# The last eight modulation half blocks weighed and summed on VectorE beside the output projections

### Which function is being tuned?

```python
mod = jax.nn.silu(c) @ w_mod[l] + b_mod[l]
sh1, sc1, gt1, sh2, sc2, gt2 = jnp.split(mod[:, None, :], N_MOD, axis=-1)
mod_c = jax.nn.silu(c_ctx) @ w_mod[l] + b_mod[l]
csh1, csc1, cgt1, csh2, csc2, cgt2 = jnp.split(mod_c, N_MOD, axis=-1)
h_lat = modulate(x, norm1_g[l], sh1, sc1)          # rmsnorm(x, g) * (1 + scale) + shift
h_ctx = modulate(ctx, norm1_g[l], csh1, csc1)
o_lat, o_ctx = token_mixer(h_lat, h_ctx, ...)
x = x + gt1 * o_lat
x = x + gt2 * conv_ffn(modulate(x, norm2_g[l], sh2, sc2), ...)
...
def merge_branches(p, y_ssd, y_att, w_o_ssd, w_o_att, w_out):
    gates = jax.nn.sigmoid(p[..., G0:D_IN])
    g_ssd, g_att = gates[..., :D_MODEL], gates[..., D_MODEL:]
    return (g_ssd * (y_ssd @ w_o_ssd) + g_att * (y_att @ w_o_att)) @ w_out
```

### Which lines change?

Half blocks 4 to 11 leave the scan and up stages. Each of their 32 pieces is loaded into one of three buffers by ScalarE's DMA queue. VectorE multiplies each half piece by the per-partition scalar of the vector and adds it to what stands in PSUM bank 7 (two instructions of 128 x 512 a piece); the last one writes `weighed` in SBUF. Once per half block TensorE sums over the 128 partitions with a matrix of ones (`modsum`, four matmuls), and `modt`, `modsel`, `modout` follow as before. Seven pieces stand beside `oa`, seventeen beside `os`, eight beside `wout`. `z_mod_steps` becomes `z_steps`, so the merge weights of the `mod` steps leave the scan.

```diff
@@ -199,12 +199,14 @@
 
-def z_mod_steps(g, j, k):
-
-    z, m = z_steps(g), lambda j: [(SHARE["mod"], [("mod", j, n)]) for n in range(4)]
-    a, b, t = m(j), m(k), lambda j: [(0.1, [("modt", j)])]
-    sel = lambda j: [(0.1, [("modsel", j)]), (0.0, [("modout", j)])]
-    return (z[:1] + a[:2] + z[1:3] + a[2:] + t(j) + z[3:6] + sel(j) + b[:2] + z[6:9] + b[2:] + t(k) + z[9:11] + sel(k) + z[11:])
+def weighted_mods():
+
+    out, late = [], []
+    for j in range(4, 12):
+        for n in range(4):
+            out.append([("mod", j, n)] + (late.pop(0) if late else []))
+        late += [[("modsum", j), ("modt", j)], [("modsel", j), ("modout", j)]]
+    return out, [s for t in late for s in t]
 
@@ -342,9 +344,9 @@
     o += [("load", 0), ("load", 1)] + merge(ssd_states(0), x[:n]) + merge(ssd_chunks(0), x[n:])
-    o += merge(ssd_states(1), z_mod_steps(0, 4, 5)) + merge(ssd_chunks(1), xbc_steps(2))
-    o += merge(ssd_states(2), z_mod_steps(1, 6, 7)) + merge(ssd_chunks(2), xbc_steps(3))
-    o += merge(ssd_states(3), z_mod_steps(2, 8, 9)) + merge(ssd_chunks(3), kv_steps())
+    o += merge(ssd_states(1), z_steps(0)) + merge(ssd_chunks(1), xbc_steps(2))
+    o += merge(ssd_states(2), z_steps(1)) + merge(ssd_chunks(2), xbc_steps(3))
+    o += merge(ssd_states(3), z_steps(2)) + merge(ssd_chunks(3), kv_steps())
     z = [s for _, t in z_steps(3) for s in t]
@@ -352,21 +354,19 @@
     o += [("fence", "att"), ("gate", 15)] + [("qpair", k) for k in range(8)] + [("gateout", 15), ("reload",)]
+    mods, end = weighted_mods()
     for m in range(8):
-        o += [("oa", m), ("ypair", 2 * m), ("ypair", 2 * m + 1)]
+        o += (mods.pop(0) if m else []) + [("oa", m), ("ypair", 2 * m), ("ypair", 2 * m + 1)]
     mem = [[("memsq", k) for k in range(8)], [("total", "mem")], [("rms", "mem")]] + [[("memh", k), ("memh", k + 1)] for k in range(0, 8, 2)]
 ...
     for m in range(8):
-        o += [("os", m)] + {0: mem[0], 2: mem[1], 3: [("root", "mem")], 4: mem[2], 5: mem[3] + mem[4], 6: mem[5] + mem[6]}.get(m, [])
+        o += mods.pop(0) + mods.pop(0) + (mods.pop(0) if m == 7 else []) + [("os", m)] + {0: mem[0], 2: mem[1], 3: [("root", "mem")], 4: mem[2], 5: mem[3] + mem[4], 6: mem[5] + mem[6]}.get(m, [])
     for m in range(8):
-        o += [("sums", "x1", m - 1)] * (m > 0) + [("wout", m)]
-    o += [("memout",), ("fence", "mix"), ("root", "x1"), ("mk", 0), ("total", "x1"), ("mk", 1), ("rms", "x1"), ("mk", 2), ("h2", 0), ("mk", 3), ("h2", 1)]
+        o += mods.pop(0) + [("sums", "x1", m - 1)] * (m > 0) + [("wout", m)]
+    o += end[:2] + [("memout",), ("fence", "mix"), ("root", "x1"), ("mk", 0), ("total", "x1"), ("mk", 1), ("modsel", 11), ("modout", 11), ("rms", "x1"), ("mk", 2), ("h2", 0), ("mk", 3), ("h2", 1)]
     o += sum(([("h2", k)] * (k > 1) + [("duo", ("up", 0), ("up", 22), k)] for k in range(8)), []) + [("mkout", m) for m in range(4)]
-    mods = []
-    for j in (10, 11):
-        mods += [[("mod", j, n)] for n in range(3)] + [[("mod", j, 3), ("modt", j)], [("modsel", j), ("modout", j)]]
     for m in range(22):
-        o += [("up", m)] + (mods.pop(0) if m >= 4 and mods else []) + [("up", 22 + m)] + (mods.pop(0) if m >= 4 and mods else []) + [("act", m)]
+        o += [("up", m), ("up", 22 + m), ("act", m)]
     o += sum(([("sums", "x2", m - 1)] * (m > 0) + [("down", m)] + [("memin",)] * (m == 1) for m in range(8)), [])
@@ -427,7 +427,7 @@
     if s[0] == "mod":
-        return [] if s[1] < 4 else [(("w_mod", s[1:], 0, 1024), 1024, False)]
+        return []
     if s[0] == "mv":
@@ -615,6 +616,7 @@
         mrow, mrow2 = sbuf("mrow", [P, 128], 203), sbuf("mrow2", [P, 128], 219)
+        weighed, modr = sbuf("weighed", [P, 2, 512], 154), sbuf("modr", [P, 3, 1024], 158)
         xw = sbuf("xw", [P, 2, 512], 204)
@@ -962,29 +964,35 @@
                         last.then_inc(*gemm_done.mark(*[("gemm", use)] * half, *[("used", p)] * (c == 1)))
+                elif k == "mod" and s[1] >= 4:
+                    if s[1:] == (4, 0):
+                        bank(("weighing",), (7,))
+                elif k == "modsum":
+                    j = s[1]
+                    b = bank(("mod", j), ring_of_gemms[0])
+                    PE.wait_ge(at("weighed", j))
+                    for q in range(4):
+                        last = e.matmul(ps[32 * q:32 * q + 32, b, 0:128], ones[:, 0:32], weighed[:, j % 2, q * 128:q * 128 + 128],
+                                        start=True, stop=True, tile_position=(0, 32 * q))
+                    last.then_inc(*mod_done.mark(("modulation", j)))
                 elif k == "mod":
 ...
                     _, j, n = s
-                    b = bank(("mod", j), (3, 4) if j < 4 else ring_of_gemms[0]) if n == 0 else bank_of(("mod", j))
+                    b = bank(("mod", j), (3, 4)) if n == 0 else bank_of(("mod", j))
                     PE.wait_ge(at("silu c"))
-                    if j < 4:
-                        w, used = mod_piece(j, n)[1], []
-                        PE.wait_ge(at("modulation landed", j, n))
-                    else:
-                        p = plan.first[s]
-                        w, used = raww[:, p % RAWS, :], [p]
-                        PE.wait_ge(at("landed", p))
+                    w = mod_piece(j, n)[1]
+                    PE.wait_ge(at("modulation landed", j, n))
                     for kk in (0, 1):
 ...
                                             start=(n == 0 and kk == 0), stop=(n == 3 and kk == 1), tile_position=(0, 32 * q))
-                    last.then_inc(*mod_done.mark(*[("raw free", x) for x in used], *[("modulation", j)] * (n == 3)))
+                    last.then_inc(*mod_done.mark(*[("modulation", j)] * (n == 3)))
                 elif k == "modsel":
 ...
                     PE.wait_ge(at("modulation rows", j))
-                    e.matmul(ps[:, b, 128:136].rearrange("p (q s) -> p q s", s=2), (mrow if j < 10 else mrow2)[:, :],
+                    e.matmul(ps[:, b, 128:136].rearrange("p (q s) -> p q s", s=2), (mrow if j < 4 else mrow2)[:, :],
                              ident.rearrange("p (q r) -> p q r", r=32)[:, :, 0:2], start=True, stop=True).then_inc(
@@ -1329,6 +1337,14 @@
 
+            def load_piece(p):
+                j, n = 4 + p // 4, p % 4
+                if p >= 3:
+                    ACTE.wait_ge(at("piece weighed", p - 3))
+                else:
+                    ACTE.wait_ge(at("pair", "qp", 2 * p + 2) + at("pair", "qp", 2 * p + 3))
+                e.dma_start(modr[:, p % 3, :], A["w_mod"][j, n, :, 0:1024]).then_inc(*modr_in[p % 3].mark(("piece landed", p)))
+
             for t, s in enumerate(plan.order):
@@ -1340,12 +1356,18 @@
                         square("in", j, xin[:, j, :])
+                elif k == "oa" and s[1] < 2:
+                    load_piece(s[1] + 1)
+                elif k == "mod" and s[1] >= 4:
+                    p = 4 * s[1] - 16 + s[2]
+                    if 1 <= p < 30:
+                        load_piece(p + 2)
                 elif k == "modt":
 ...
                     ACTE.wait_ge(at("modulation", j))
-                    if j != 2:
-                        ACTE.wait_ge(at("modulation turned", {0: 2, 3: 0, 1: 3, 4: 1}.get(j, j - 1)))
-                    e.copy((mrow if j < 10 else mrow2)[:, :], ps[:, bank_of(("mod", j)), 0:128]).then_inc(*a_step.mark(("modulation rows", j)))
+                    if j not in (2, 4):
+                        ACTE.wait_ge(at("modulation turned", {0: 2, 3: 0, 1: 3}.get(j, j - 1)))
+                    e.copy((mrow if j < 4 else mrow2)[:, :], ps[:, bank_of(("mod", j)), 0:128]).then_inc(*a_step.mark(("modulation rows", j)))
                 elif k == "h1":
@@ -1535,6 +1557,7 @@
                         e.dma_start(yraw[:, 4 * i:4 * i + 4, :], A["ysc"][:, 4 * i:4 * i + 4, :]).then_inc(*y_back[i].mark(("y back", i)))
+                    load_piece(0)
                 elif k == "qpair":
@@ -2006,6 +2029,30 @@
                             *v_made.mark(("free", "sq1", ("in", j)), *[("free", "sq1", ("in", 0))] * (j == 1), *[("squares", "in")] * (j == 7)))
+                elif k == "mod" and s[1] >= 4:
+                    _, j, n = s
+                    p = 4 * j - 16 + n
+                    DVE.wait_ge(at("piece landed", p))
+                    for kk in (0, 1):
+                        i = 2 * n + kk
+                        x, c = modr[:, p % 3, kk * 512:kk * 512 + 512], cs_[:, 2 * i:2 * i + 1]
+                        so_far = ps[:, 7, :]
+                        if i == 0:
+                            if j > 4:
+                                DVE.wait_ge(at("weighed", j - 1))
+                            e.tensor_scalar(so_far, x, c, None, ALU.mult).then_inc(*v_step.mark())
+                        elif i < 7:
+                            after_last()
+                            e.scalar_tensor_tensor(out=so_far, in0=x, scalar=c, in1=so_far, op0=ALU.mult, op1=ALU.add).then_inc(
+                                *v_step.mark(*[("piece weighed", p)] * kk))
```

(16 more changed lines are left out.)

### What did one profiled run look like?

The page is one execution under the profiler, slowest core; times in us unless marked ns, Lnnn a source line. Parts: engine busy times, 40 slices in busy tenths (PEclk is TensorE's granted clock), DMA queues, the critical chain, the costliest instruction groups (busy, mean ns, idle before and its releaser), DMA issues.

```text
span 2080.9 us, 28706 instructions
## 1 busy us (share of the span) xinstructions
PE 1978.5 (95%) x11502; PEld 1613.8 (78%) x11502; DVE 1060.2 (51%) x1715; ACT 923.1 (44%) x1825; POOL 813.4 (39%) x452
## 2 busy tenths in 40 slices
PE   6989999989999999999999999999899989999997
PEld 4867786869777777888778888877677777788886
DVE  5577867775666656334454431147754565611112
ACT  3475747574455544223434432235544443522222
POOL 1212212222433315564344444443653450654443
PEclk9999999999999999999999999999999999999999
DMA  7244545453321215324242233353122213323231
GB/s 294 74 155 157 187 153 184 153 202 132 118 66 51 61 41 202 112 96 157 81 172 91 92 104 134 100 172 101 54 65 76 81 51 93 140 91 102 93 102 61
DMA packets 91604, 241.93 MB, mean 116 GB/s; under 512 B 28112, under 2 KB 31312, under 8 KB 90064
## 3 DMA queue, kind: packets, MB, share of 16 engines
q1 hardware_dynamic: 88064, 231.46, 33.4%
q10 hardware_dynamic: 3408, 8.65, 1.1%
HBM read 222.61 MB, written 14.29 MB: 114 GB/s over the span
## 4 chain that ended last, share of the span: by engine, by line
PE 76%; DVE 10%; ACT 5%; POOL 3%; issue 2%; DMA 2%; SPq 1%; ACTq 0%; DVEq 0%; POOLq 0%
PE ps L830 20%; PE ps L831 19%; PE ps L832 19%; PE ps L1092 2%; PE ps L1167 1%; PE ps L1154 1%; ACT stt__97 L1438 1%; POOL wlo L2612 1%; PE ps L1142 1%; PE ps L887 1%; DMA modwc<-in_w_mod 1%; DVE ec L2135 1%; PE ps L1069 1%; PE ps L888 1%; PE ps L889 1%
## 5 line engine op out<-in xcount | busy, mean ns | idle before, releaser
L2612 POOL TENSOR_TENSOR wlo<-raww,whi 128x1024 fp32r<-128x1024 f32 (+3 forms) x251 | 587.5, 2346 | 920.7 <-ACT whi L1291 909.1
L1291 ACT CAST whi<-raww 128x1024 fp32r<-128x1024 f32 (+2 forms) x284 | 285.0, 1006 | 203.4 <-PE ps L832 161.9
L830 PE MATMUL ps<-hT_h,whi 128*128 128x512 f32 (+1 forms) x688 | 259.4, 377 | 2.3 <-POOL wlo L2612 0.8
L831 PE MATMUL ps<-hT_l,whi 128*128 128x512 f32 (+1 forms) x688 | 251.6, 366 | 0.0
L832 PE MATMUL ps<-hT_h,wlo 128*128 128x512 f32 (+1 forms) x688 | 251.2, 365 | 0.0
L830 PE MATMUL ps<-H_h,whi 128*128 128x512 f32 x480 | 190.9, 398 | 3.5 <-ACT Pf L1326 3.5
L831 PE MATMUL ps<-H_l,whi 128*128 128x512 f32 x480 | 188.0, 392 | 0.0
L832 PE MATMUL ps<-H_h,wlo 128*128 128x512 f32 x480 | 187.8, 391 | 0.0
L1891 DVE SCALAR_TENSOR_TENSOR gt<-gt,ps 128x512 f32<-128x512 f32 x40 | 27.5, 687 | 247.9 <-PE ps L832 247.9
L830 PEld LDWEIGHTS ps<-hT_h,whi 128*128 128x128 f32 x688 | 130.7, 190 | 27.7 <-issue 5.6
L831 PEld LDWEIGHTS ps<-hT_l,whi 128*128 128x128 f32 x688 | 130.6, 190 | 22.0 <-issue 2.2
(11 more groups left out here) (535 smaller groups left out, 4472.4 us busy)
## 6 DMA issues: line engine op xcount, KB each, us to landing
ec<-csd SPq DMA_DIRECT2D x32, 1024.0 KB, 8.0
raww<-in_w_up SPq DMA_DIRECT2D x44, 512.0 KB, 3.7
raww<-in_w_mod SPq DMA_DIRECT2D x32, 512.0 KB, 3.9
raww<-in_w_xbc SPq DMA_DIRECT2D x24, 512.0 KB, 5.5
raww<-in_w_gl SPq DMA_DIRECT2D x24, 512.0 KB, 3.5
raww<-in_w_z SPq DMA_DIRECT2D x16, 512.0 KB, 5.6
raww<-in_w_g SPq DMA_DIRECT2D x16, 512.0 KB, 3.6
raww<-in_w_os SPq DMA_DIRECT2D x16, 512.0 KB, 3.6
```

What stands on the lines that cost most here:

```text
L830: e.matmul(o, whi[:, i, c], hi(k)[:, t0:t1], start=(k == 0), stop=False)
L831: e.matmul(o, whi[:, i, c], lo(k)[:, t0:t1], start=False, stop=False)
L1291: e.copy(o, x.rearrange("p (k c) -> p k c", c=64) if p == plan.first["dt", 0] else x).then_inc(*w_high.mark(("high", p)))
L2612: e.tensor_tensor(o, x, h.bitcast(F32), ALU.subtract).then_inc(*p_wlow.mark(("split", p), ("raw free", p)))
```

### What were the times without the change?

| what | value |
|---|---|
| time, median of 3 runs | 2082.89 us (2082.32 to 2084.29) |
| span of the profiled execution | 2080.9 us |
| TensorE busy (PE) | 1978.5 us, 95% |
| VectorE busy (DVE) | 1060.2 us, 51% |
| ScalarE busy (ACT) | 923.1 us, 44% |
| GpSimd busy (POOL) | 813.4 us, 39% |
| share of the chain that ended last | PE 76%, DVE 10%, ACT 5%, POOL 3% |
| DVE `gt<-gt,ps` 128x512, one SBUF and one PSUM input, mean | 687 ns |
| DMA | 241.93 MB, mean 116 GB/s |

### What happened to the run time?

New time over old: 1.0149, so slower.

The changed kernel takes 2115.14 us (median of 4 runs, 2112.88 to 2116.20); beside it the kernel before took 2082.66 us. The ratio is 1.0149, with a 95% interval of 1.0136 to 1.0161: 32 us slower, where 2072.5 us and a range of 2063 to 2084 us had been forecast.

What follows compares the result with a forecast made beforehand. The prediction took TensorE to bound the kernel where the change acts. Gains of 5.2 us (up stage) and 7.7 us (scan) minus 2.6 us (sums) made 10.3 us, so 2072.5 us, range 2063 to 2084 us.

Steps and rivals of the forecast that it cites:

- so they cost nothing: Beside the projections: VectorE's 64 added instructions, some 44 us at 687 ns each, run where it is busy 2.7 to 15.6 us of 20.
- the prediction had 2.6 us more: On a full TensorE: eight added sums of four matmuls, half of 0.645 us each, cost 2.6 us in all.
- Three buffers cover the loads: Beside the projections: with three buffers the loading of the pieces was to add no time.
- 5.2 us were forecast: Up stage: it has no gaps, so the 5.2 us of TensorE time its pieces took come back whole.
- 7.7 us were forecast: Scan: half of the 15.5 us that its pieces cost TensorE comes back, 7.7 us.
- the rival: Scan: three rounds of states become VectorE-bound, each losing 5 us more than freed; about 2095 us; slower by over 0.2% given 0.14.
- gaps would open again: Scan: the pieces also filled gaps; TensorE already waited 9.2 us for VectorE's scaled inputs, so only half comes back.
- 10.3 us forecast: Whole kernel: total gain, 5.2 us from the up stage plus 7.7 us from the scan minus 2.6 us for the sums.

### Why was the prediction wrong?

**The main cost was a wait that the prediction left out.** It said that VectorE's 64 instructions run beside projections where VectorE is mostly idle, "so they cost nothing". They were priced by how full VectorE is, and not by when each ends. TensorE needs their result once per half block, and for half blocks 5 to 8 the sum stood right behind VectorE's last piece with no projection between. VectorE does that piece only after it has taken the last projection out of PSUM, which it can't begin before TensorE has ended it. So TensorE waited for work that could only start once TensorE stopped: four times, for 3.7, 7.2, 7.3 and 5.5 us, 23.8 us in all. The stage of the projections, from the first load for `oa` to that for `up`, took 46.3 us more, where the prediction had 2.6 us more. With the sums reading a half block that was ready long ago, and every instruction and place kept, the kernel took 2082.6 us instead of 2115.1 us. With the sums moved behind one more projection it took 2092.1 us. The wait is the main cause: taken away in these two ways it gave back 32.6 and 23 us of the 32 us lost; the second way made a new wait of 4.2 us for ScalarE's copy, with clock lost behind it.

**The waits also cost clock.** TensorE's granted clock was 1.00 through the projections before the change. After it, the 20 us stretches with such a wait in them, or right behind one, show 0.83 to 0.96, and the mean over the stage was 0.94, 17 us of clock. With the wait alone taken away, the 20 us stretches from 860 to 940 us, which had shown 0.83 to 0.90, all had 1.00. So the price of a 7 us wait was more than 7 us: 32.6 us came back for waits of 23.8 us. The Trainium skill, on the page "TensorE: Matmul & The Clock Gate", section "HAM oscillation — how this bites in real kernels", describes waits inside a matmul loop that make the clock fall again each time round; by that rule the trace agrees, since a 20 us stretch below 1.00 holds or follows each wait.

**How long a wait was went by what VectorE had to do between.** The first, of 3.7 us, held the step that takes the projection out, the low parts of two blocks of the scan output and the two weighing instructions. The third, of 7.3 us, also held the root for another norm, a step of which is GpSimd's: VectorE sat idle 2.4 us for it. The fourth, of 5.5 us, held four instructions on the memory (1.65 us). In the second, of 7.2 us, two VectorE instructions behind the projection took 1.93 and 2.71 us, while GpSimd made two low parts for 5.1 us; in the third and the fourth wait, with GpSimd idle beside them, the same two took 0.69 us each. ScalarE, held at the load of a piece until VectorE had weighed an earlier one, had begun the high parts late (idle for 4.5 us), so GpSimd's work fell on VectorE's. Moving the sums and the first load didn't change that: there the two instructions took 1.60 and 2.74 us at the same projection, again beside two low parts, but no sum of TensorE waited for them. The Trainium skill, "SBUF — State Buffer", section "Who interferes with whom", states that a VectorE instruction with two SBUF inputs contends with a GpSimd instruction that reads SBUF; these two have two SBUF inputs each, and the trace agrees as far as these few cases go. No run isolated it.

**"Three buffers cover the loads" failed at the first piece.** Its load stood behind 4 MB on the same queue and landed after 19.9 us, against a median of 4.3 us. With that load alone put first the kernel took 2109.5 us, 5.7 us less, although the second piece's load then took 18.7 us. For the later pieces the buffers covered VectorE, but not ScalarE, which issues the loads: it was held for a free buffer eight times, 27.8 us in all.

**The sums were mis-sized a little.** Estimated at 2.6 us for eight, they took 4.1 us in the changed kernel, part of it at the lower clock, and 3.4 us with the sums later and the first load ahead. The turns (`modsel`), which the prediction left out, moved from the scan and the up stage into the full stage too: 2.1 us there.

**The gains were there, and larger than said.** The up stage gave back 7.3 us where 5.2 us were forecast (the turns and copies went along). The scan gave 10.5 us where 7.7 us were forecast, so the rival, that rounds of scan states would become bound by VectorE, did not come about. The scan gave back less than the 15.5 us that its pieces had cost, as the prediction said, but not for its reason, that gaps would open again. TensorE's idle time between 190 us and the first load of the gate weights hardly grew (15.6 us in 318.4 before, 16.3 us in 307.7 after). What was lost is clock, whose mean over that stretch fell from 0.99 to 0.97, about 6 us. Why it fell there was not tried.

**A part that the change doesn't touch moved as well.** From the down projection to the end the same instructions took 5.3 us longer, at 0.97 instead of 0.98 granted clock. With the sums later and the first load ahead they took 3.2 us longer than before. What makes the clock fall more often there stays open.

**What the best arrangement brought.** With the sums apart, the first load ahead and one turn later the kernel took 2080.2 us, 0.9975 (0.9963 to 0.9988) of the kernel before, about half of the 10.3 us forecast. In its profiled execution (2078.5 us) the time to the first load for `oa` is 9.5 us shorter than before and the up stage 6.9 us shorter, together more than the 12.9 us forecast for them. But the projections are 10.6 us longer instead of 2.6 us (2.4 us more idle time, 3.0 us of sums and 1.7 us of turns up to the first load for `up`, and a clock of 0.99), and the rest behind the up stage is 3.4 us longer at a lower clock.

### What carries over to other kernels?

When work moves to an idle engine, ask where its result goes back. If TensorE takes it in at a step, and the other engine's last instruction stands behind the evacuation of the product that TensorE has just ended, TensorE stops for the whole of that chain; put at least one full product between the last instruction and the step that waits for it, and the same between that step and the next one that needs another engine's answer to it. A free engine makes the work cheap only if the hand-over has slack in both lists of steps.

Here every wait of 3.7 to 7.3 us in a stage where TensorE was full cost its length and then some clock; count both. And look at what stands ahead of the first load on a queue that had no such traffic before.

### What was not expected of the hardware?

- Matmuls of 128x512 right behind a wait of 7.2 us took 0.63 us each instead of 0.39 us: the clock had fallen by the time the wait ended.
- With 448 TensorE instructions less TensorE was busy for 2.6 us more (1978.5 us before, 1981.1 us after): more of the rest ran at the lower clock, whose mean fell from 0.987 to 0.973. Busy time alone isn't work.
- A wait of 4.2 us was enough. In the kernel with the sums later and the first load ahead the 20 us stretch from 900 to 920 us, with the one wait of that length, had a clock of 0.83, and the stretches on either side 1.00. With that wait taken away it had 1.00.

```profile
880.00:900.00 20.00, 20.00 (x99) 16.38 (x98) 11.93 (x17) 4.79 (x6) 10.81 (x5) 1.00 0.56 173
900.00:920.00 20.00, 15.80 (x67) 12.52 (x66) 13.00 (x24) 7.24 (x14) 15.16 (x13) 0.83 0.63 195
920.00:940.00 20.00, 20.00 (x96) 16.14 (x95) 6.83 (x10) 4.75 (x7) 8.51 (x5) 1.00 0.49 145
```

- Even a wait of 1.85 us was enough in one kernel and not in another. With the sums later, the first load ahead and one turn later, TensorE waited 1.85 us for a low part at 852 us, and some matmuls behind it took 0.63 us each instead of 0.39 us (stretch 840 to 860 us at 0.91). With the sums reading an earlier half block, a wait of the same length at 858 us left them at 0.39 us (stretches 840 to 880 us at 1.00). What makes the difference stays open.
